# Turning normalized blocks by transposing DMAs in place of TensorE transposes in a decoder layer

## The edit

The blocks of norms 1 to 5 are no longer turned by TensorE. SyncE (SP) issues one transposing DMA for each block, from the scaled block in SBUF straight into `hT` or `hTq`: 80 in all. Norm 0 stays as it was. Four semaphores, one for each block number modulo 4, count the turns; VectorE waits for a turn where it waited for TensorE, to write the same buffer again, and TensorE waits for all four blocks of a quarter. In the side work the first two blocks of a quarter are issued after the last up projection of the quarter before; for norm 2 the other two follow the first store of the old quarter, for norm 4 all four are issued together. The entries "turn" that stay in the order of the side work take no time of TensorE, and only place VectorE's scaling of a quarter's last two blocks.

```diff
@@ -310,15 +310,14 @@
                     downs = [("down", q, 8 * g + k) for k in range(8)]
                     if g == NG - 1 and q < 3:
                         t = 4 * q + 4
-                        downs = [("turn", q + 1, t), ("turn", q + 1, t + 1)] + downs[:4] + [("turn", q + 1, t + 2)] + \
-                            downs[4:6] + [("turn", q + 1, t + 3)] + downs[6:]
+                        downs = downs[:3] + [("turn", q + 1, t + 2)] + downs[3:4] + [("turn", q + 1, t + 3)] + downs[4:]
                     out += downs
     return out
 
 
 def side_time(a):
 
-    return 1730 if a[0] in ("gate", "up") else 470 if a[0] == "turn" else 216 * len(GROUPS[a[2] // 8])
+    return 1730 if a[0] in ("gate", "up") else 0 if a[0] == "turn" else 216 * len(GROUPS[a[2] // 8])
 
 
 SIDE_FIRST, SIDE_LAST = 12, 236
...
@@ -385,12 +381,12 @@
             at = max(at + 1, sq + 2)
             mine[sq].square.append((3, t))
             mine[at].hb.append((3, t))
-            mine[at + 1].turn.append((3, t))
     else:
         for t in range(NT):
             i = where["down", t // 4, 24 + 2 * (t % 4) + 1]
             mine[i + 1].fsquare.append(t)
-            mine[i + 3].fscale.append(t)
+            later = where["turn", t // 4 + 1, 4 * (t // 4) + 7] + 2 if t < 12 else 0
+            mine[max(i, later) + 3].fscale.append(t)
...
@@ -639,6 +632,35 @@
     def side_y(p, q, k):
 
         return 128 * (p + 1) + 32 * q + k
+
+
+    def turned(tn, t):
+
+        return 16 * (4 * (tn - 1) + t // 4 + 1)
+
+    def sp_turn(e, tn, t):
+
+        e.wait_ge(dve_hb, 16 * tn + t + 1)
+        if t >= 4 or tn > 1:
+            e.wait_ge(d_t[t % 4], turned(tn, t) - 16)
+        if tn in (1, 5):
+            src = hb[:, t % 2, :]
+        else:
+            src = hbn[t % 2]
+        if tn in (2, 4):
+            dst = hTq[:, :, t % 4 * 128:(t % 4 + 1) * 128]
+        else:
+            dst = hT[:, :, t * 128:(t + 1) * 128]
+        if tn == 1 and t == 0:
+            e.wait_ge(pe_up, NIT)
+        if tn == 2 and t == 0:
+            e.wait_ge(d_x[4], 32)
+            e.wait_ge(d_x[5], 32)
+        if tn == 3 and t == 0:
+            e.wait_ge(pe_pj, 96)
+        if tn == 5 and t == 0:
+            e.wait_ge(pe_pj, 192)
+        e.dma_start(out=dst, in_=src, transpose=True).then_inc(d_t[t % 4], 16)
 
     block = es.enter_context(nc.Block())
 
@@ -750,10 +772,15 @@
         for b in range(NT):
             e.wait_ge(dve_y, (NG - 1) * 32 + 2 * b + 2)
             e.dma_start(out=x_mid[0][b], in_=x_sb[:, b, :]).then_inc(d_x[b], 16)
+            if b >= 1:
+                sp_turn(e, 1, b - 1)
             if 8 <= b < 12:
                 sp_xq(e, 0, 0, b - 8)
+        sp_turn(e, 1, NT - 1)
         e.wait_ge(pe_down, 128)
         sp_gainq(e, g_ffn1)
+        for t in range(4):
+            sp_turn(e, 2, t)
 
         for q in range(4):
             if q < 3:
@@ -770,9 +797,22 @@
                 e.dma_start(out=CS.rearrange("p s t -> p (s t)"), in_=cs_mid).then_inc(d_cs, 16)
                 for t in range(4, 12):
                     sp_ring(e, 3, t)
+                    sp_turn(e, 3, t - 4)
+                for t in range(8, 12):
+                    sp_turn(e, 3, t)
+            if q < 3:
+                e.wait_ge(pe_up, NIT + side_no(0, q, NCH - 1) + 1)
+                sp_turn(e, 2, 4 * q + 4)
+                sp_turn(e, 2, 4 * q + 5)
             for b in range(4):
                 e.wait_ge(dve_y, side_y(0, q, 24 + 2 * b + 2))
                 e.dma_start(out=x_mid[1][4 * q + b], in_=x_sb[:, b, :]).then_inc(d_xq[b], 16)
+                if q < 3 and b == 0:
+                    sp_turn(e, 2, 4 * q + 6)
+                    sp_turn(e, 2, 4 * q + 7)
+            if q == 3:
+                for t in range(12, 16):
+                    sp_turn(e, 3, t)
             if q < 3:
                 for b in range(4):
                     sp_xq(e, 0, q + 1, b)
@@ -788,11 +828,18 @@
             e.dma_start(out=x_mid[0][b], in_=out_x(0, b)).then_inc(d_xo[(b - 4) % 6], 16)
             if b >= 6 and b + 4 < NT:
                 sp_out_load(e, b + 4)
+            if b in (4, 9):
+                t = 0 if b == 4 else 2
+                sp_turn(e, 4, t)
+                sp_turn(e, 4, t + 1)
 
         for q in range(4):
             if q < 3:
                 for b in range(4):
                     sp_ring(e, 4, 4 * q + 4 + b)
+                e.wait_ge(pe_up, NIT + side_no(1, q, NCH - 1) + 1)
+                for t in range(4 * q + 4, 4 * q + 8):
+                    sp_turn(e, 4, t)
                 e.wait_ge(dve_hb, 64 + 4 * q + 8)
...
@@ -827,7 +876,8 @@
         wg_v, wu_v = ffn_w[f % 2][0:2]
         if f == 3 and c == 3:
 
-            e.wait_ge(pe_tr, 80)
+            e.wait_ge(d_t[1], turned(4, 13))
+            e.wait_ge(d_t[3], turned(4, 15))
         held = ring_before(f, c, NWG)
         if held:
             e.wait_ge(pe_gate, held[0] * NIT + FFN_POS[held[1], 3] + 1)
...
@@ -1338,15 +1374,15 @@
             e.wait_ge(dve_aT, NIT + n + 1)
         elif kind == "down":
             e.wait_ge(dve_y, n + 1)
-        elif kind == "turn":
-            e.wait_ge(act_hT, n + 1)
+        elif kind == "ffn":
+            e.wait_ge(dve_aT, n)
         else:
             e.wait_ge(dve_t2, n)
 
     def pe_side_gate(e, p, q, c, c2):
         n = side_no(p, q, c)
         if c == 0:
-            e.wait_ge(act_hT, 16 * (1 + 2 * p) + 4 * q + 4)
+            pe_hT_quarter(e, 2 + 2 * p, q)
         e.wait_ge(d_qg[n % 3], 16 * (n // 3 + 1))
         pe_side_bank(e, c2)
...
@@ -1380,14 +1416,6 @@
         ins.then_inc(pe_down, 1)
         ck["kind"], ck["n"] = "down", yi
 
-    def pe_side_turn(e, tn, t, bank):
-
-        i = 16 * tn + t
-        e.wait_ge(dve_hb, i + 1)
-        for dc in range(8):
-            ins = e.transpose(pb[bank].bitcast(BF16)[:, dc * 128:(dc + 1) * 128], hbn[i % 2][:, dc * 128:(dc + 1) * 128], ident[:])
-        ins.then_inc(pe_tr, 1)
-
     def pe_side(e, p, a, c2, c3):
 
         kind, q, k = a
...
@@ -1602,8 +1582,6 @@
             if f % 2 == 1 and i == 0:
                 e.wait_ge(pool_add, 64 * (f // 2 + 1))
             e.activation(out=sg[:, k, :], in_=pb[k], func=AF.Silu).then_inc(act_silu, 1)
-            if f == 3 and i < 2:
-                act_turn(e, 5, NT - 2 + i)
             if f == 0 and (c, tq) == (NHEAD, 3):
                 e.wait_ge(dve_init, 3)
...
@@ -1742,17 +1710,19 @@
         e.wait_ge(act_rt, ROOT_ROUND[tn] * 16 + t + 1)
         if t == 0:
             e.wait_ge(d_gain, 16 * GAIN_ROUND[tn])
-        if t >= 2:
+        if tn == 0 and t >= 2:
             e.wait_ge(pe_tr, i - 1)
-        elif tn == 1:
-            e.wait_ge(pe_tr, tn * 16)
+        elif tn == 1 and t < 2:
+            e.wait_ge(pe_tr, 16)
+        elif t >= 2:
+            e.wait_ge(d_t[(t - 2) % 4], turned(tn, t - 2))
         e.scalar_tensor_tensor(out=hb[:, k, :], in0=x_sb[:, t, :], scalar=rstd[:, 0, t:t + 1], in1=gain,
                                op0=ALU.mult, op1=ALU.mult).then_inc(dve_hb, 1)
 
-    def dve_turn(e, tn, t):
-        e.wait_ge(pe_tr, tn * 16 + t + 1)
+    def dve_turn(e, t):
+        e.wait_ge(pe_tr, t + 1)
         e.tensor_copy(out=hT[:, :, t * 128:(t + 1) * 128],
-                      in_=pt_of(tn, t).rearrange("p (c t) -> p c t", c=8)).then_inc(dve_hT, 1)
+                      in_=pt[t % 2].rearrange("p (c t) -> p c t", c=8)).then_inc(dve_hT, 1)
...
@@ -2027,7 +1998,7 @@
         if i == 32:
             e.wait_ge(d_x[6], 32)
         elif i >= 34:
-            e.wait_ge(pe_tr, i - 1)
+            e.wait_ge(d_t[(t - 2) % 4], turned(tn, t - 2) if t >= 2 else turned(tn - 1, t + 14))
         e.scalar_tensor_tensor(out=hbn[i % 2], in0=side_x(tn, t), scalar=rsq[:, t % 8:t % 8 + 1], in1=gainq,
                                op0=ALU.mult, op1=ALU.mult).then_inc(dve_hb, 1)
```

More of the change, by code:

```diff
@@ L152, in __init__ @@
         self.side_a, self.side_b, self.gate_up, self.down = [], [], [], []
-        self.square, self.hb, self.turn, self.fsquare, self.fscale = [], [], [], [], []
+        self.square, self.hb, self.fsquare, self.fscale = [], [], [], []
 def unit_batches(seq, u):
@@ L338, in place_side @@
             a = order[k]
-            if a[0] == "turn" and a[2] % 4 >= 2 and where["turn", a[1], a[2] - 2] >= i:
-                break
             due -= side_time(a)
@@ L363, in make_side @@
         mine[5].hb, mine[6].hb, mine[10].hb = [(tn, 0)], [(tn, 1)], [(tn, 2), (tn, 3)]
-        mine[10].side_b, mine[11].side_b = [("turn", 0, 0), ("turn", 0, 1)], [("turn", 0, 2), ("turn", 0, 3)]
     for q in range(3):
@@ L371, in make_side @@
         for k in range(2):
-            mine[where["turn", q + 1, t + k]].hb.append((tn, t + 2 + k))
+            mine[where["turn", q + 1, t + 2 + k]].hb.append((tn, t + 2 + k))
     for a, i in where.items():
@@ L550, in build_nc @@
     pb = [pall[:, i, :] for i in range(8)]
-    pt = [[pb[i].bitcast(BF16) for i in two] for two in ((0, 1), (2, 3), (4, 5))]
+    pt = [pb[i].bitcast(BF16) for i in (4, 5)]
```

(76 more changed lines are left out.)

2 lines of the change are left out of this document (removed).

## The program it belongs to

```python
D_MODEL, BATCH, SEQ, D_FF = 1024, 16, 2048, 2816

def rmsnorm(x, g):
    xf = x.astype(jnp.float32)
    y = xf * lax.rsqrt(jnp.mean(xf * xf, axis=-1, keepdims=True) + EPS)
    return (y * g.astype(jnp.float32)).astype(x.dtype)

def swiglu(x, w_gate, w_up, w_down):
    return (jax.nn.silu(x @ w_gate) * (x @ w_up)) @ w_down

# one layer
x = x + 0.5 * swiglu(rmsnorm(x, ffn1_norm), ffn1_gate, ffn1_up, ffn1_down)
h = rmsnorm(x, mix_norm)
proj = h @ w_in      # q, k, v of 4 differential heads and 8 dilated sliding-window heads
...                  # rotary embedding, both attentions, concat
x = x + jnp.concatenate([a_out, b_out], axis=-1) @ w_out
x = x + 0.5 * swiglu(rmsnorm(x, ffn2_norm), ffn2_gate, ffn2_up, ffn2_down)
return rmsnorm(x, final_norm)
```

## The kernel as it stood

| | us |
|---|---|
| median of 3 runs | 3062.24 |
| the profiled execution | 3058.45 |
| its span on the slowest core | 3056.9 |
| TensorE (PE) busy | 2806.8 |
| VectorE (DVE) busy | 1501.1 |
| ScalarE (ACT) busy | 1286.9 |
| GpSimd (POOL) busy | 771.6 |

### One profiled run, no edit

How to read it: one execution, slowest core, us unless ns; L and a number is a source line. 1 busy time by engine, 2 the same in 40 slices (tenths; PEclk the granted TensorE clock), 3 DMA queues, 4 the chain that set the end, 5 groups by cost and what they waited for, 6 DMA issues and landing times.

```text
span 3056.9 us, 55440 instructions; the slowest of 8 cores (3017.1 to 3056.9 us)
## 1 busy us (share of the span) xinstructions
PE 2806.8 (92%) x17862; PEld 1369.0 (45%) x18192; DVE 1501.1 (49%) x2402; ACT 1286.9 (42%) x1872; POOL 771.6 (25%) x1100
## 2 busy tenths in 40 slices
PE   5999999899999989898789998998998979999999
PEld 2444444444444545444344444554444434444444
DVE  3356426565555545445435655555554545234225
ACT  4211116556655444445425666544455345101114
POOL 0010010633434233322124444343333220010010
PEclk9999999999999999999899999999999989999999
DMA  6242035544466665756474444757676655131132
GB/s 170 35 76 43 21 56 169 91 73 80 80 132 117 122 122 100 163 112 137 131 184 73 81 80 84 153 102 137 119 121 145 104 118 132 28 56 32 18 56 111
DMA packets 136066, 302.83 MB, mean 99 GB/s; under 512 B 16112, under 2 KB 16240, under 8 KB 135536
## 3 DMA queue, kind: packets, MB, share of 16 engines
q0 software_dynamic: 104256, 189.84, 39.0%
q1 hardware_dynamic: 31536, 109.43, 10.4%
HBM read 448.10 MB, written 40.89 MB: 160 GB/s over the span
## 4 chain that ended last, share of the span: by engine, by line
PE 75%; DMA 7%; issue 7%; DVE 5%; ACT 4%; POOL 2%; DVEq 0%; ACTq 0%; SPq 0%; POOLq 0%
PE pall L1061 10%; PE pall L1069 9%; PE pall L1378 9%; PE pall L1353 8%; PE pall L1084 8%; PE pall L1362 7%; PE pall L1142 6%; DMA x_sb<-ffn_gate 4%; PE pall L1256 3%; PE pall L1307 3%; PE pall L1183 2%; PE pall L1147 2%; DMA U<-w_out 2%; PE pall L1198 1%; PE pall L1271 1%
## 5 line engine op out<-in xcount | busy, mean ns | idle before, releaser
L1645 ACT ACTIVATE U<-pall 128x1024 bf16<-128x1024 f32 (+1 forms) x472 | 440.3, 933 | 382.7 <-PE pall L1183 293.2
L1604 ACT ACTIVATE U<-pall 128x512 f32<-128x512 f32 x176 | 105.1, 597 | 687.0 <-PE pall L1061 687.0
L1353 PE MATMUL pall<-x_sb 128*128 128x512 bf16 x1337 | 330.1, 387 | 50.8 <-DMA x_sb<-ffn_gate 41.6
L1378 PE MATMUL pall<-x_sb 128*128 128x512 bf16 x1347 | 334.1, 381 | 18.1 <-issue 5.9
L1061 PE MATMUL pall<-hT,U 128*128 128x512 bf16 x1380 | 334.2, 383 | 9.0 <-DVE hT L1754 5.5
L1775 DVE TENSOR_TENSOR U<-U,pall 128x512 bf16<-128x512 f32 x176 | 121.0, 688 | 441.7 <-PE pall L1069 437.1
L1069 PE MATMUL pall<-hT,U 128*128 128x512 bf16 x1378 | 331.4, 381 | 3.3 <-DMA U<-ffn_up 1.7
L1362 PE MATMUL pall<-x_sb 128*128 128x512 bf16 x1350 | 326.9, 383 | 7.6 <-issue 4.1
L1985 DVE SCALAR_TENSOR_TENSOR x_sb<-x_sb,pall 128x512 f32<-128x512 f32 x176 | 121.0, 687 | 425.5 <-ACT x_sb L1560 424.9
L1142 PE MATMUL pall<-hT,U 128*128 128x512 bf16 x1253 | 301.6, 379 | 7.8 <-ACT junk L1629 3.8
L1084 PE MATMUL pall<-U 128*128 128x512 bf16 x1378 | 305.1, 379 | 1.6
(11 more groups left out here) (130 smaller groups left out, 3550.8 us busy)
## 6 DMA issues: line engine op xcount, KB each, us to landing
x_sb<-ffn_gate POOLq DMA_DIRECT2D x176, 256.0 KB, 6.0
x_sb<-ffn_up POOLq DMA_DIRECT2D x176, 256.0 KB, 6.5
x_sb<-ffn_down POOLq DMA_DIRECT2D x176, 256.0 KB, 7.7
x_sb<-x_mid SPq DMA_DIRECT2D x53, 512.0 KB, 13.5
x_mid<-x_sb SPq DMA_DIRECT2D x44, 512.0 KB, 3.5
x_sb<-x SPq DMA_DIRECT2D x38, 512.0 KB, 12.5
U<-w_in POOLq DMA_DIRECT2D x48, 256.0 KB, 6.4
U<-ffn_gate POOLq DMA_DIRECT2D x44, 256.0 KB, 7.0
```

Of the source, the lines that this page charges most:

```text
L1353: ins = e.matmul(pb[2], lhsT=wgq[:, n % 3, dc, :], rhs=hTq[:, dc, :], start=dc == 0, stop=dc == 7)
L1378: ins = e.matmul(pb[2 + k % 2], lhsT=aTq[:, n % 8, b * 128:(b + 1) * 128], rhs=wdq[:, n % 6, dh * 512:(dh + 1) * 512], start=c == grp[0], ...
L1645: e.activation(out=PT[:, b.n % 4, :, lo:hi], in_=pall[:, 0:2, lo:hi], func=AF.Exp, scale=0.125).then_inc(act_e, 1)
```

## A guess before measuring

The prediction took TensorE to bound the kernel where the change acts, busy 370.6 of 400 us in the first attention with its side FFN. Sum: 3062 - 70 removed + 49 of latency and traffic = 3041 us, range 2995 to 3135.

## Timing with the edit

Change in run time: +0.64%.

The kernel got slower: 3088.49 us median against 3061.39 us, and a ratio of 1.0064 (95% interval 1.0036 to 1.0092), some 20 us (0.0064 of 3061). The medians hold executions in which one die ran at a lower granted clock; the ratio leaves them out, so it is the figure to go by.

What follows compares the result with a forecast made beforehand.

Steps and rivals of the forecast that it cites:

- the places of the latency: Turn latency was charged at two places: +15 us behind the first FFN and +24 us at the six side quarters.
- +24 us at the six later quarter boundaries: At the six side quarters, turns come in two dependent pairs behind the last up projection: +4 us each.
- The boundary behind the first FFN: A norm buffer is held about 7.3 us, slower than the output blocks, and the last turn hides behind nothing: +15 us.
- The removal, 70 us: TensorE loses 52 us of transposes at L1046 and L1388, and most of 18 us idle just ahead of L1388.
- One turn, 6 us: One transposing DMA was estimated at 6 us, from plain ones of 256 KB landing in 6.0 to 7.7 us.
- the way to the slow side: A turn takes 12 us; each quarter stalls 15 us, the first boundary 50: about 3142 us; slower by over 2%: 0.30.
- Weights later by 10 us: The 20 MB of turns share engines with the weights, so the 41.6 us wait ahead of side gates grows some 10 us.

## Review

### Why the prediction was wrong

Forecast was 3041 us, 21 us faster; by the ratio of 1.0064 the kernel became some 20 us slower. The stated range, 2995 to 3135 us, was wide enough to hold that, but the direction was wrong, and so was where the time would go.

**Main cause of the outcome.** The first four turns of norm 2 run beside the side FFN's first loads of weights. A turn is 1056 packets, nearly all of 256 B. Of SyncE's queue and the weight queue the DMA engines moved equally many packets there (1210 and 1227 in 15 us), so the fourth turn landed after 23.0 us and not 3.1, and TensorE stood still for 20.9 us ahead of the first side gate. With these four turns alone put back on TensorE the stretch lost nothing, and the kernel was at 0.9989 of the kernel before (0.9966 to 1.0012), not 1.0064; averaged over their executions the median core took 3046.7 us and not 3061.5. With the turns kept but the weights held back, the fourth landed after 3.2 us. With plain copies in 256 B pieces TensorE still waited 20.4 us, in 2048 B pieces 6.1 us.

**The step that failed: the places of the latency.** The sum put nothing on the first side gate, where 20.8 us were lost. It charged the latency where the diff's dependent pairs stand instead, +24 us at the six later quarter boundaries. There TensorE waited 1.3 us for turns at all of them together, as it had down projections to do meanwhile, and the boundaries became 21.7 us shorter. Nor did the sum have anything for the boundary ahead of the last FFN (+8.5 us), the output blocks of attention 0 (+8.6 us) and the fourth quarter of attention 0's side work, in which most of norm 3 is turned (+8.2 us, although 7.6 us of transposes went there). The boundary behind the first FFN was foreseen: +15 us, less some 10.5 us of removed transposes, against 6.7 us lost.

**The removal, 70 us: half right.** It was 52 us of TensorE's work and 18 us of idle time ahead of the side transposes. The 21.7 us of the six boundaries support it, for 24 blocks whose transposes had taken 15.3 us. Another 10.6 us were saved between the last side work of attention 0 and its output blocks, but of these 8.5 us are a shorter wait for `w_out`, which the sum did not have; that was luck. At the two stage boundaries the work also went (21 us), but there it did not set the pace once the turns had latency: with norms 1 and 5 back on TensorE they were 0.0 and 0.2 us over before.

**One turn, 6 us: right as a median, useless as a forecast.** The medians were 3.5 to 5.3 us in four of the five norms, and 9.0 to 11.6 us in norm 3. The time hung on the slowest turns, up to 23.0 us. The forecast had read how long 256 KB takes, and not in how many packets, nor what stood in the queues at each place. It did name short pieces as the way to the slow side, but put the damage at the six quarters and at the first boundary.

**The ways of the smaller losses.** In attention 1's output blocks, ahead of the last FFN, the first turn stood in SyncE's own queue behind residual loads, in packets of 4096 B; from 2560 to 2575 us hardly any of the turn's own packets ran (q1 is SyncE's queue, q0 that of the weights):

```profile
q1 hardware_dynamic: 835, 3.04, 53.7%
q0 software_dynamic: 831, 1.52, 53.5%
```

VectorE needs that turn's buffer and works in order, so it did not add the output blocks either:

```profile
DVE hb L1719 <- DMA hT<-hb: 15.6, 1, 15.6
```

Behind the first FFN VectorE waited 11.9 us for turns, and TensorE 9.3 us for the last one. In norm 3 VectorE waited 14.7 and 5.1 us for turns, in attention 0's output blocks 11.2 us. These last two places were read from the traces and not tried by themselves.

**Weights later by 10 us: wrong.** The wait for the gate weights went from 41.6 to 42.6 us in all. The 41.6 us were also read wrongly, as the main idle time of the stretch from 540 to 940 us: they are of the whole run, and of the 29.4 us in which TensorE was idle in that stretch 1.3 us were a wait for gate weights.

**What was left out: the clock.** The median over cores of the time at the lower level went from 104 to 177 us of the span. Part of it is the idle stretch itself. Where work falls into it, it is paid for: the first gate's eight matmuls took 3.57 us and not 1.89. How much the clock took in all I did not isolate.

### What to carry to other kernels

Before moving work to a DMA, count its packets for one engine and look at what else is queued at that moment, in the other queues and in its own: packets times (own packet + the other queue's packet) is an estimate of its time there, here 66 pairs of 0.03 and 0.18 us for a turn and as much again for the turn ahead of it. Charge latency place by place: a turn with down projections behind it was free here, while the same turn ahead of a stage's first matmul, or holding a buffer of an engine that works in order, cost 7 to 21 us. A change that wins in some places and loses in others is worth splitting: 44 of the 80 turns made the kernel 0.3% faster (ratio 0.9953 to 0.9984), all 80 made it 0.6% slower. And a stretch that got shorter is not yet the saving that was planned: look at which wait ended it, before and after.

### What the runs showed of the hardware that I had not expected

- Two queues with work moved equally many packets, whatever their sizes: 1210, mostly of 256 B, beside 1227, mostly of 2048 B, and 835, mostly of 4096 B, beside 831, mostly of 2048 B, so that a queue's share of the bytes followed its packet size.
- The records of a transposing DMA and of a plain one in 256 B pieces look alike, 1056 and 1040 packets a block. Alone they land in 3.1 and 3.0 us, beside the weights in 23.0 and 22.4 us, against 2.3 and 8.2 us for a plain copy in 2048 B pieces. Transposing shows in the issue: 1.22 us on SyncE against 0.59 us.
- An issue on SyncE can itself take long beside other traffic: 12.74 us for the fourth turn, 1.22 us with the weights held back. With the plain 256 B copies the issue of the fourth took 0.59 us and that of the load behind it 10.98 us. What holds it up is not shown.
- The Trainium skill, "Advanced Engine Details and Errata", section "X-Bar Transpose (TRN2)", says that transposing DMAs are as fast as regular ones. Against a plain copy in equally short pieces the runs agree (3.1 and 3.0 us alone, 23.0 and 22.4 us beside the weights). Against a plain copy in 2048 B pieces they do not (2.3 and 8.2 us), and there the measurement decides.
